# The loop over the two layers written out as straight code, without the work begun for a third layer

### What is the reference?

```python
DEPTH, SEQ, D_MODEL, D_FF, PLE_DIM = 2, 256, 1024, 2816, 256
...
    for i in range(DEPTH):
        x = x + 0.5 * swiglu(rms_norm(x, ffn1_norm[i]), ffn1_w_gate[i], ffn1_w_up[i], ffn1_w_down[i])
        h = rms_norm(x, mix_norm[i])
        proj = h @ w_in[i]
...
        y_mix = jnp.concatenate([y_gla.astype(x.dtype), y_diff.astype(x.dtype), y_conv.astype(x.dtype)], axis=-1)
        x = x + y_mix @ w_out[i]
        x = x + 0.5 * swiglu(rms_norm(x, ffn2_norm[i]), ffn2_w_gate[i], ffn2_w_up[i], ffn2_w_down[i])
        gate = jax.nn.sigmoid(rms_norm(x, ple_norm[i]) @ ple_w_gate[i])
        x = x + gate * (p[i] @ ple_w_proj[i])
    return x
```

### Which lines change?

On all five engines the hardware loop over the layers becomes a Python loop, so that each engine's stream holds both layers one after the other, with constants for what was computed from the layer register. The inner hardware loops over the FFN chunks stay. `chain[0] = 0` restarts the count of the in-engine steps for each layer. What belongs to a third layer is left out behind the second: two unit loads, two units' splits, the gain row, the two scalings, the two transposes and their splits.

```diff
--- before.py
+++ after.py
@@ -353,7 +353,7 @@
 
             chunk(0, 0, 0, layer)
             sp.dma_start(X[:, :, xhalf(1)], x[:, :, xhalf(1)]).then_inc(x_rest_loaded, 16)
-            with sp.Fori(0, DEPTH) as layer:
+            for layer in range(DEPTH):
 
                 def ffn(f):
                     row, u0 = DEPTH * f + layer, U_FFN[f]
@@ -397,7 +397,8 @@
                                     for j in (0, 1)])
 
 
-                chunk(0, 0, UNITS, layer + 1)
+                if layer + 1 < DEPTH:
+                    chunk(0, 0, UNITS, layer + 1)
 
             for half in (0, 1):
                 for tok in (0, 1):
@@ -420,11 +421,13 @@
             pool.wait_ge(rel_stored, 16)
             pool.dma_start(WB[:], bass.AP(scratch, P - 1, [[511, P], [512 * P, 8], [1, WIN]])).then_inc(rel_loaded, 16)
             pool.dma_start(CM[:], masks).then_inc(masks_loaded, 16)
-            with pool.Fori(0, DEPTH) as layer:
+            for layer in range(DEPTH):
                 pool.wait_ge(x_half.sem, x_half.at(layer, 0))
                 pool.dma_start(SM[:], small[layer]).then_inc(small_ready.sem, 16)
                 pool.dma_start(PT[:], pt[layer]).then_inc(pt_ready.sem, 16)
                 for q in (1, 2, 3, 4):
+                    if q == 4 and layer + 1 == DEPTH:
+                        continue
 
                     pool.wait_ge(xs_ready.sem, xs_ready.at(layer, 4 * q))
                     pool.dma_start(GB[:], gains[bass.ds(4 * layer + q, 1), :].partition_broadcast(P)).then_inc(gain_ready.sem, 16)
@@ -486,7 +489,8 @@
                 norm_fill(0, tok, A0)
             split(0)
             split(1)
-            with act.Fori(0, DEPTH) as layer:
+            for layer in range(DEPTH):
+                chain[0] = 0
 
                 def head(q, A, u):
 
@@ -744,12 +748,13 @@
                                              scale=RS[:, tok:tok + 1]).then_inc(pg_tanh.sem, 1)
                     if half == 0:
                         split(92)
-                        act.wait_ge(x_half.sem, x_half.at(layer, 14))
-
-                        split(UNITS)
-                        for tok in (0, 1):
-                            norm_fill(4, tok, A0)
-                        split(UNITS + 1)
+                        if layer + 1 < DEPTH:
+                            act.wait_ge(x_half.sem, x_half.at(layer, 14))
+
+                            split(UNITS)
+                            for tok in (0, 1):
+                                norm_fill(4, tok, A0)
+                            split(UNITS + 1)
                 counted["act"] = chain[0]
 
 
@@ -820,7 +825,8 @@
             norm_fill(0, 1, A0)
             split(0)
             split(1)
-            with dve.Fori(0, DEPTH) as layer:
+            for layer in range(DEPTH):
+                chain[0] = 0
 
                 def head(q, A, u):
                     if q == 0:
@@ -1188,13 +1194,14 @@
                         nc.vector.scalar_tensor_tensor(xv, SQ[:, tok, :], 0.5, xv, ALU.mult, ALU.add).then_inc(x_half.sem, 1)
                     if half == 0:
                         split(92)
-
-                        scaled(4, 0, 0)
-                        scaled(4, 0, 1)
-                        split(UNITS)
-                        norm_fill(4, 0, A0)
-                        norm_fill(4, 1, A0)
-                        split(UNITS + 1)
+                        if layer + 1 < DEPTH:
+
+                            scaled(4, 0, 0)
+                            scaled(4, 0, 1)
+                            split(UNITS)
+                            norm_fill(4, 0, A0)
+                            norm_fill(4, 1, A0)
+                            split(UNITS + 1)
                 counted["dve"] = chain[0]
 
 
@@ -1252,7 +1259,7 @@
 
             norm_fill(0, 0)
             norm_fill(0, 1)
-            with pe.Fori(0, DEPTH) as layer:
+            for layer in range(DEPTH):
 
                 def ht_fill(f, c, i=0):
                     pe.wait_ge(h_ready.sem, h_ready.at(layer, 6 * i + (2 * (f * CHUNKS + c) + 2)))
@@ -1549,8 +1556,9 @@
                 pe.wait_ge(pg_tanh.sem, pg_tanh.at(layer, 2))
                 unit_tok1(91, A1, range(4), PAIR[1], True, False)
 
-                norm_fill(4, 0)
-                norm_fill(4, 1)
+                if layer + 1 < DEPTH:
+                    norm_fill(4, 0)
+                    norm_fill(4, 1)
                 unit(92, A1, range(4, 8), PAIR[1], False, True)
     return counted
 
```

### What does the profiler show before the change?

How to read it: one execution, slowest core, us unless ns; L and a number is a source line. 1 busy time by engine, 2 the same in 40 slices (tenths; PEclk the granted TensorE clock), 3 DMA queues, 4 the chain that set the end, 5 groups by cost and what they waited for, 6 DMA issues and landing times.

```text
span 1101.1 us, 15006 instructions
## 1 busy us (share of the span) xinstructions
PE 1057.9 (96%) x4992; PEld 876.6 (80%) x4992; DVE 662.8 (60%) x802; ACT 584.9 (53%) x698; POOL 14.7 (1%) x30
## 2 busy tenths in 40 slices
PE   5999938999999999999989999999999999999998
PEld 4888836889888888888868888888888888888886
DVE  4555405569987555545565455456899765455457
ACT  4655304466875555444455554444687565453436
POOL 0000000000000000000000000000000000000000
PEclk9999969999999999999999999999999999999999
DMA  7655658664424655556566555555542465655573
GB/s 255 209 177 188 138 107 313 211 202 155 129 76 165 209 181 189 163 181 192 188 218 191 191 164 177 166 202 189 177 153 82 130 210 182 199 165 160 179 242 115
DMA packets 146240, 196.00 MB, mean 178 GB/s; under 512 B 6928, under 2 KB 103328, under 8 KB 146176
## 3 DMA queue, kind: packets, MB, share of 16 engines
q1 hardware_dynamic: 142960, 184.97, 51.5%
q0 software_dynamic: 3216, 10.24, 4.1%
HBM read 192.03 MB, written 3.15 MB: 177 GB/s over the span
## 4 chain that ended last, share of the span: by engine, by line
PE 89%; DMA 5%; DVE 2%; issue 1%; ACT 1%; SPq 0%; DVEq 0%; ACTq 0%
PE bank L1216 27%; PE bank L1218 27%; PE bank L1217 27%; DMA raw<-w_down 4%; PE bank L1244 3%; DVE wlo L778 1%; PE bank L1385 1%; ACT whi L460 1%; PE bank L1331 1%; PE bank L1347 1%; PE bank L1373 1%; PE bank L1458 1%; PE bank L1357 0%; PE bank L1446 0%; DMA X<-x 0%
## 5 line engine op out<-in xcount | busy, mean ns | idle before, releaser
L778 DVE TENSOR_TENSOR wlo<-raw,whi 128x2048 fp32r<-128x2048 f32 (+2 forms) x188 | 401.2, 2135 | 374.5 <-ACT whi L460 374.2
L460 ACT ACTIVATE whi<-raw 128x2048 fp32r<-128x2048 f32 (+2 forms) x188 | 336.2, 1791 | 308.0 <-PE bank L1218 260.7
L1216 PE MATMUL bank<-whi,A0hi 128*128 128x512 f32 (+1 forms) x896 | 353.5, 395 | 7.0 <-DVE wlo L778 6.7
L1218 PE MATMUL bank<-whi,A0lo 128*128 128x512 f32 (+1 forms) x896 | 348.1, 388 | 0.0
L1217 PE MATMUL bank<-wlo,A0hi 128*128 128x512 f32 (+1 forms) x896 | 347.5, 388 | 0.0
L1216 PEld LDWEIGHTS bank<-whi,A0hi 128*128 128x128 f32 x896 | 169.6, 189 | 40.2 <-DVE wlo L778 7.1
L1218 PEld LDWEIGHTS bank<-whi,A0lo 128*128 128x128 f32 x896 | 169.1, 189 | 33.7
L1217 PEld LDWEIGHTS bank<-wlo,A0hi 128*128 128x128 f32 x896 | 169.7, 189 | 31.2
L1216 PE MATMUL bank<-whi,HThi 128*128 128x512 f32 x352 | 138.4, 393 | 2.7 <-DVE wlo L778 2.7
L1218 PE MATMUL bank<-whi,HTlo 128*128 128x512 f32 x352 | 137.2, 390 | 0.0
L1217 PE MATMUL bank<-wlo,HThi 128*128 128x512 f32 x352 | 137.0, 389 | 0.0
(11 more groups left out here) (186 smaller groups left out, 746.3 us busy)
## 6 DMA issues: line engine op xcount, KB each, us to landing
raw<-w_gate SPq DMA_DIRECT2D x90, 512.0 KB, 3.7
raw<-w_up SPq DMA_DIRECT2D x90, 512.0 KB, 4.7
raw<-w_down SPq DMA_DIRECT2D x64, 512.0 KB, 3.9
raw<-w_in SPq DMA_DIRECT2D x32, 512.0 KB, 4.2
raw<-w_down SPq DMA_DIRECT2D x48, 256.0 KB, 4.0
raw<-w_out SPq DMA_DIRECT2D x16, 512.0 KB, 4.4
raw<-ple_gate SPq DMA_DIRECT2D x16, 512.0 KB, 4.1
raw<-w_in SPq DMA_DIRECT2D x16, 400.0 KB, 3.6
```

The costliest lines, as they stand in the source:

```text
L460: nc.scalar.activation(whi[u % RING][:, 0:n], raw[u % RING][:, 0:n], ACT.Copy).then_inc(hi_ready.sem, 1)
L778: nc.vector.tensor_tensor(wlo[u % RING][:, 0:n], raw[u % RING][:, 0:n], whi[u % RING][:, 0:n].bitcast(f32), ALU.subtract).then_inc(lo_read ...
L1216: nc.tensor.matmul(out, a[0][:, k, t], whi[slot][:, c], start=first, stop=False)
L1218: return nc.tensor.matmul(out, a[1][:, k, t], whi[slot][:, c], start=False, stop=last)
```

### How long did it take before?

| what | before |
|---|---|
| median time of three runs | 1102.38 us |
| span of the profiled execution (its own time) | 1101.1 us |
| TensorE matmul busy | 1057.9 us, 96% |
| VectorE busy | 662.8 us, 60% |
| ScalarE busy | 584.9 us, 53% |
| chain that ended last | TensorE 89%, DMA 5%, VectorE 2%, issue 1%, ScalarE 1% |
| TensorE idle, longest | 17.0 us in the first layer, behind a VectorE operation; 6.7, 4.6 and 4.0 us |

### What was expected?

The prediction took TensorE's matmuls, 96% of the span busy, as the bound; 5.6 us between the layers plus 1.35 at the end, about 7 us, gave 1102.4 - 7 = 1095.4 us, range 1092.5 to 1098.5.

### What happened to the run time?

New time over old: 0.9934, so faster.

The kernel after takes 1095.53 us (median of four runs, 1094.16 to 1096.03) against 1102.57 us before in the same session (1101.66 to 1103.28). The ratio is 0.9934, 95% interval 0.9922 to 0.9947: faster by 0.66%, or 7.04 us. The profiled executions differ by 1101.1 - 1093.9 = 7.2 us.

A forecast was written before the change was run, and what follows sets the result against it.

The forecast's parts named there:

- The turn of the loop: Between the layers: straight code starts VectorE's scaling some 4 us earlier, so nearly all of TensorE's 3.98 us idle goes.
- The lower clock behind the gap: After TensorE's gap between layers: some 3.2 us of matmuls at half rate (clock 0.50) would take 1.6 us.
- The end: Before TensorE's last unit: without third-layer transposes it starts near 1089.5 us, saving 1.25 us plus 0.1 us less for restarting.
- the splits, loads and scalings, put at nothing: Third-layer work off TensorE: nothing for VectorE, ScalarE or DMA work removed; the last matmul does not wait for VectorE's splits and scalings.
- Some tenths from constant wait targets: Waits with constant targets: may add some tenths of a us of gain, outside the summed 7 us.
- The rival, that twice as long straight code would have to be fetched at several places for 4 us each: An engine on the path stands for about 4 us at three places, giving about 1107 us; unlikely, slower given 0.04.

### Why was the prediction right?

The main cause of the measured gain, 7.04 us or 0.66%, is the turn of VectorE's hardware loop, the step from the end of its body back to its start, between the two layers: 5.64 us between the layers go with the loops, and 1.37 us at the end with the work begun for a third layer. VectorE stood 4.21 us at the turn with nothing to wait for, and the transposes that TensorE needed next hang on VectorE's scaling. With all five engines straight and the third layer's work kept, the kernel took 1096.28 us; with VectorE's loop alone put back into it, 1102.02 us, as the kernel before (1102.03). With only VectorE's loop of the kernel before written straight it took 1097.05 us. The forecast gain was 5.6 + 1.35 = 6.95 us, and both terms came out within 0.05 us.

**The turn of the loop, said to be nearly all of TensorE's 3.98 us of idle time: right.** The scaling starts 0.89 us after the last update begins instead of 4.90, which is 4.01 us earlier. TensorE's idle time before the transposes went from 3.98 to 0.41 us; the remaining 0.4 us fits what TensorE's own turn had cost a little earlier (its first matmul of the next layer came 0.62 us behind the one before, instead of 0.23), which had only shortened the later wait.

**The lower clock behind the gap, said to be 1.6 us: right in size here.** From VectorE's scaling to its first update of X in the second layer the time shrank from 159.05 to 157.42 us, by 1.63 us, with a granted clock of 1.00 where it had been 0.50. That idle time causes it was shown by itself: with 17 extra matmuls in the gap, and VectorE still looped, the clock stayed at 1.00 and the kernel took 2.28 us less than without them (1099.74 against 1102.02). That the size was 1.6 us hung on when the clock fell: with VectorE's loop alone left in place the same term was 2.55 us. The prediction had read the length of the slow stretch from the trace, so its size holds for this trace and is no rule. By the Trainium skill, "TensorE: Matmul & The Clock Gate", "Part 1: The HAM clock gate", the clock of TensorE's array drops to 1.2 GHz when it is idle and depends on how busy it has been. These traces agree: 0.50 of 2.4 GHz behind a gap of 3.98 us, and 1.00 where 0.41 us were left of it. Together the two terms made 5.64 us, forecast as 5.6.

**The end, said to be 1.35 us from transposes in front of TensorE's last unit: right.** The stretch from VectorE's update of X ahead of the last unit to its last update went from 12.24 to 10.87 us. Straight code with the leftover work kept had 12.24 us. Leaving out the transposes and their copies alone, with loads and splits kept, gave 10.94 us: 1.30 of the 1.37 us. The 1.35 us were forecast for the transposes alone, so that term was 0.05 us too high, and the splits, loads and scalings, put at nothing, are worth the other 0.07 us.

**Some tenths from constant wait targets: not seen.** From VectorE's first update of X in the second layer to the one ahead of the last unit it is 354.34 us before and after, to 0.01 us. The first layer, up to its last update, was 0.16 us shorter; but the changed kernel itself had that update at 567.26 us in one trace and at 565.26 in another, and across all the traces it lay between 565.24 and 567.42 us. So 0.16 us are within the variation between executions and show no gain.

**The rival, that twice as long straight code would have to be fetched at several places for 4 us each: wrong.** No engine of the changed kernel shows idle time from "issue" longer than 0.5 us between the first update of the second layer and its end, and the two instruction queues carried 30 and 17 packets instead of 32 and 32. Putting VectorE's loop alone back raised the second from 18 to 23; writing VectorE's alone straight in the kernel before lowered it from 32 to 27. By the Trainium skill, "Runtime: NRT & Kernel Launch", "Instruction fetch mechanics", instructions are fetched ahead in sequence, and a taken branch to a place outside what is held must wait for a fetch. By that rule the layer loop costs and straight code does not, as measured, and the packet counts go the same way; but each step to straight code also executes fewer instructions (13547 against 15006 for the whole change, 13585 against 13994 for VectorE alone), so the counts do not show a fetch at the turn. That the 4.2 us are the wait for such a fetch, and not something else in the turn, no run here shows.

### What carries over to other kernels?

A hardware loop's turn costs most on the engine that the bottleneck engine waits for just behind it: look for idle time ended by "issue" at the loop's edge, and follow whose work hangs on it. Here writing out one engine's loop gave 4.85 of 5.64 us between the layers, and writing out the others the rest. Price a gap of some 4 us on TensorE at more than its length, since here the clock behind it fell too (gaps of 0.4 to 0.5 us at the same place left it at 1.00), and look for work begun ahead for an iteration that does not come, above all where it stands on the bottleneck engine before the last piece of real work; what overlapped on the other engines was worth 0.07 us here.

### What did the runs show of the hardware that was not expected?

- The turn of a loop is far from the same on all engines: VectorE stood 4.14 to 4.21 us and ScalarE 3.60 to 3.79 us in every trace in which they were looped, while TensorE's own turn added only 0.39 us between two matmuls in the kernel before (0.62 us in place of 0.23) and 0.19 us with VectorE alone straight (0.42 us). Why TensorE's is so short stays open. TensorE's and ScalarE's first operations of the second layer in the kernel before:

```profile
565.55 0.39 PE L1218 MATMUL bank<-whi,A1lo 128*128 128x512 f32 x1
...
566.17 0.49 PE L1216 MATMUL bank<-whi,A0hi 128*128 128x512 f32 x1 [0.24 <-issue]
...
570.45 0.63 ACT L481 ACTIVATE SQ<-X 128x512 f32<-128x512 f32 x1 [3.79 <-issue]
```

- Nearly the same gap brought different costs of clock: 3.98 us of idle time cost 1.63 us more behind it, and 4.39 us cost 2.55, because the clock fell earlier relative to the resumption (a mean of 0.63 from 570 to 571 us, ahead of the transposes at 571.30 us, against 0.97 from 573 to 574 us in the kernel before, with its transposes at 573.15 us). The window of the kernel before:

```profile
573.00:574.00 1.00, 0.85 (x7) 0.75 (x8) 0.61 (x2) 0.16 (x1) 0.00 (x0) 0.97 0.00 0
```

- The kernel with all engines but VectorE straight had the longest stretch between the layers of all, 164.89 us against 163.95 before: TensorE came sooner to the same wait and stood longer at it, 4.39 in place of 3.98 us.
